# RWKV triangular solver: identity carried inside the masked blocks instead of seeded in the banks, and the b tokens turned before the first level

## The edit

The diagonal of the gram block, of the level masks and of the level-1 mask becomes one. p and t therefore come out complete from each level's matmuls, banks start anew at every level, and the identity matmuls of p fall away. VectorE now masks the gram block, adds the identity and makes p from it (six operations of 128x512), in place of two copies on ScalarE and four operations on VectorE. The product `r_c` moves behind the copies of t. `fill("tb")` moves ahead of level 1's `u`. VectorE's block split and shift of the gate tile (`ahead(23), mixed_with_last("g0")`) move behind the first level's mask. ScalarE's order is otherwise kept.

```diff
-        lev.append((row // (2 * s) == col // (2 * s)) & (row // s > col // s))
+        lev.append((row // (2 * s) == col // (2 * s)) & (row // s > col // s) | (row == col))
...
-    put("level1T", (row // 2 == col // 2) & (row < col))
+    put("level1T", (row // 2 == col // 2) & (row <= col))
...
-                for b in range(2):
-                    act.wait_ge(mix_pe.sem, mix_pe.at(l, f"gb{b}"))
-                    nc.scalar.activation(M1[:, 8 * b:8 * b + 8, 0, :], bank[4 + b][:].rearrange("p (g i) -> p g i", g=8),
-                                         ACT.Copy).then_inc(mix_act.sem, mix_act.step(f"m1_{b}"))
                 squares("qsq", 0, H, 2 * H, True)
...
+                upper = con("upper").rearrange("p (s i) -> p s i", s=2)
+                eyes = con("eyes").unsqueeze(1).to_broadcast((P, 8, C))
                 for b in range(2):
-                    dve.wait_ge(mix_act.sem, mix_act.at(l, f"m1_{b}"))
-                    V_.tensor_tensor(eight(pC, b), bank8(4 + b), con("level1T").unsqueeze(1).to_broadcast((P, 8, C)),
-                                     ALU.mult).then_inc(mix_dve.sem, mix_dve.step(f"p1a{b}"))
+                    dve.wait_ge(mix_pe.sem, mix_pe.at(l, f"gb{b}"))
+                    V_.tensor_tensor(M1[:, 8 * b:8 * b + 8, 0, :], bank8(4 + b), upper[:, 0:1, :].to_broadcast((P, 8, C)),
+                                     ALU.mult).then_inc(mix_dve.sem, mix_dve.step(f"m1a{b}"))
                 for b in range(2):
-                    dve.wait_ge(mix_dve.sem, mix_dve.at(l, f"p1a{b}"))
-                    V_.tensor_tensor(eight(pC, b), eight(pC, b), con("eyes").unsqueeze(1).to_broadcast((P, 8, C)),
-                                     ALU.add).then_inc(mix_dve.sem, mix_dve.step(f"p1_{b}"))
+                    m1 = M1[:, 8 * b:8 * b + 8, 0, :]
+                    dve.wait_ge(mix_dve.sem, mix_dve.at(l, f"m1a{b}"))
+                    V_.tensor_tensor(m1, m1, eyes, ALU.add).then_inc(mix_dve.sem, mix_dve.step(f"m1_{b}"))
+                for b in range(2):
+                    dve.wait_ge(mix_dve.sem, mix_dve.at(l, f"m1_{b}"))
+                    V_.tensor_tensor(eight(pC, b), M1[:, 8 * b:8 * b + 8, 0, :],
+                                     con("level1T").unsqueeze(1).to_broadcast((P, 8, C)),
+                                     ALU.mult).then_inc(mix_dve.sem, mix_dve.step(f"p1_{b}"))
                 scale("v1"), ahead(20), mixed_with_last("v1")
...
                 scale("v3"), ahead(22), mixed_with_last("v3")
-                per_chunk(lambda c: V_.tensor_tensor(grouped(AR[:, :, 1, :])[:, c], chunked(rT)[:, c],
-                                                     E_c[:, c, :, 1:C + 1],
-                                                     ALU.mult)).then_inc(mix_dve.sem, mix_dve.step("r_c"))
                 scale("g0")
                 for b in range(2):
                     dve.wait_ge(mix_pe.sem, mix_pe.at(l, f"ti{b}"))
                     V_.tensor_copy(eight(tC, b), bank8(b)).then_inc(mix_dve.sem, mix_dve.step(f"t0_{b}"))
-                ahead(23), mixed_with_last("g0")
-                upper = con("upper").rearrange("p (s i) -> p s i", s=2)
+                per_chunk(lambda c: V_.tensor_tensor(grouped(AR[:, :, 1, :])[:, c], chunked(rT)[:, c],
+                                                     E_c[:, c, :, 1:C + 1],
+                                                     ALU.mult)).then_inc(mix_dve.sem, mix_dve.step("r_c"))
...
                 masked_u(1)
+                ahead(23), mixed_with_last("g0")
...
                 tile("v1"), tile("v2"), tile("v3")
-                for b in range(2):
-                    pe.wait_ge(mix_dve.sem, mix_dve.at(l, f"p1_{b}"))
-                    pe.wait_ge(mix_dve.sem, mix_dve.at(l, f"pr_v{1 + b}"))
-                    ins = mm(bank[2 + b][:], ident, pC[:, 8 * b:8 * b + 8, :].rearrange("p g i -> p (g i)"),
-                             start=True, stop=False, skip_group_check=True)
-                    ins.then_inc(mix_pe.sem, mix_pe.step(f"tp{b}"))
                 tile("g0")
                 eyes = con("eyes")
                 for b in range(2):
+                    pe.wait_ge(mix_dve.sem, mix_dve.at(l, f"p1_{b}"))
                     pe.wait_ge(mix_dve.sem, mix_dve.at(l, ("pr_v3", "pr_g0")[b]))
                     for j in range(8):
-                        ins = both(bank[b][:, 64 * j:64 * (j + 1)], pC[:, 8 * b + j, :], eyes, j == 0, False,
-                                   skip_group_check=True)
+                        ins = both(bank[b][:, 64 * j:64 * (j + 1)], pC[:, 8 * b + j, :], eyes, True, True)
                     ins.then_inc(mix_pe.sem, mix_pe.step(f"ti{b}"))
...
+                fill("tb")
                 for k in LV:
                     for b in range(2):
                         pe.wait_ge(mix_dve.sem, mix_dve.at(l, f"t0_{b}" if k == 1 else f"tc{k - 1}_{b}"))
-                        if k == 1:
-                            pe.wait_ge(mix_dve.sem, mix_dve.at(l, "p1_1"))
                         for j in range(8):
                             g = 8 * b + j
                             ins = both(bank[4 + b][:, 64 * j:64 * (j + 1)], M1[:, g, 0, :], tC[:, g, :], True, True)
                         ins.then_inc(mix_pe.sem, mix_pe.step(f"u{k}_{b}"))
                     last = k == LEVELS
-                    if k == 1:
-                        fill("tb")
                     for b in range(2):
                         if b < len(FILLS[k]):
                             fill(FILLS[k][b])
...
-                                ins = both(bank[b][:, 64 * j:64 * (j + 1)], pC[:, g, :], uC[:, g, :], False,
-                                           k == LEVELS - 1, skip_group_check=True)
+                                ins = both(bank[b][:, 64 * j:64 * (j + 1)], pC[:, g, :], uC[:, g, :], True, True)
...
-                            ins = both(bank[2 + b][:, 64 * j:64 * (j + 1)], uC[:, g, :], pC[:, g, :], False, last,
-                                       skip_group_check=True)
+                            ins = both(bank[2 + b][:, 64 * j:64 * (j + 1)], uC[:, g, :], pC[:, g, :], True, True)
```

More of the change, by code:

```diff
@@ L221 @@
          + tile_steps("r0", "kkms", *newton("kk"), "kkw", "lc") + tile_steps("r1", "kk", "kk2", "a_c", "b_c") + tile_steps("r2")
-         + tile_steps("r3") + tile_steps("v0", "p1a0", "p1a1", "p1_0", "p1_1") + tile_steps("v1")
-         + tile_steps("v2", "kmod") + tile_steps("v3", "r_c") + ["pr_g0", "t0_0", "t0_1", "sh_g0"]
-         + pair("um1") + ["kss", "qkms"] + newton("qk") + ["rqs", "k_c", "tc1_0"] + pair("br") + ["tc1_1"]
+         + tile_steps("r3") + tile_steps("v0", "m1a0", "m1a1", "m1_0", "m1_1", "p1_0", "p1_1") + tile_steps("v1")
+         + tile_steps("v2", "kmod") + tile_steps("v3") + ["pr_g0", "t0_0", "t0_1", "r_c"]
+         + pair("um1") + ["sh_g0"] + ["kss", "qkms"] + newton("qk") + ["rqs", "k_c", "tc1_0"] + pair("br") + ["tc1_1"]
          + pair("um2") + ["kn", "kx", "tc2_0"] + pair("gk") + ["tc2_1", "qg"]
@@ L234 @@
                    "mu_k3", "lw", "kksq", "kv_e", "mu_r0", "ksq0", "qe0", "qe1", "E", "einv", "mu_r1", "ksq", "qsq0",
-                   "mu_r2", "mu_r3", "kf", "mu_v0", "m1_0", "m1_1", "qsq", "mu_v1", "mu_v2", "mu_v3", "mu_g0", "gs0"]
+                   "mu_r2", "mu_r3", "kf", "mu_v0", "qsq", "mu_v1", "mu_v2", "mu_v3", "mu_g0", "gs0"]
          + pair("tb") + pair("tv") + pair("pc1") + pair("tk") + pair("pc2") + pair("pc3")
@@ L239 @@
          + [f"yhi{4 + j}" for j in range(HP)] + ["rsq"])
-MIX_P = (["prm1", "prm", "rb", "latss", "latb", "peT", "z", "a", "kkss", "kkb", "gb0", "gb1", "tp0", "tp1", "ti0", "ti1"]
+MIX_P = (["prm1", "prm", "rb", "latss", "latb", "peT", "z", "a", "kkss", "kkb", "gb0", "gb1", "ti0", "ti1"] + pair("tb")
          + [x for k in LV for x in [f"u{k}_0", f"u{k}_1"]
-            + (pair("tb") if k == 1 else [])
             + [y for b in range(2) for y in (pair(FILLS[k][b]) if b < len(FILLS[k]) else [])
```

## What the kernel has to compute

```python
def step(state, inp):
    r_t, w_t, k_t, v_t, a_t, b_t = inp
    sa = jnp.einsum('bhvk,bhk->bhv', state, a_t)
    state = state * w_t[:, :, None, :] + sa[..., None] * b_t[:, :, None, :] + v_t[..., None] * k_t[:, :, None, :]
    return state, jnp.einsum('bhvk,bhk->bhv', state, r_t)
```

## Baseline

| | |
|---|---|
| time, median of 3 runs (lowest to highest) | 1171.42 us (1171.36 to 1176.49) |
| profiled execution, span | 1174.9 us |
| TensorE busy | 1150.5 us (98%) |
| VectorE busy | 799.6 us (68%) |
| ScalarE busy | 561.2 us (48%) |
| chain that ended last, TensorE's share | 83% |
| mean granted TensorE clock | 0.988 of full |

### Its profile

The page is one execution under the profiler, slowest core; times in us unless marked ns, Lnnn a source line. Parts: engine busy times, 40 slices in busy tenths (PEclk is TensorE's granted clock), DMA queues, the critical chain, the costliest instruction groups (busy, mean ns, idle before and its releaser), DMA issues.

```text
span 1174.9 us, 27231 instructions
## 1 busy us (share of the span) xinstructions
PE 1150.5 (98%) x10722; PEld 1062.9 (90%) x10724; DVE 799.6 (68%) x1462; ACT 561.2 (48%) x991; POOL 1.7 (0%) x10
## 2 busy tenths in 40 slices
PE   7999999999999999999999999999999999999998
PEld 6999999999978799999989999989999788999997
DVE  4666667888634976666686666677885468666665
ACT  4444444586333544444454444465843344444443
POOL 0000000000000000000000000000000000000000
PEclk8999999999998999999999999999999999999999
DMA  6666665744000366666556666666520014666663
GB/s 188 200 188 183 182 191 166 186 129 127 4 2 1 115 201 186 181 189 183 183 158 187 190 179 189 185 165 171 144 93 4 3 49 133 196 190 183 184 191 125
DMA packets 243958, 173.41 MB, mean 148 GB/s; under 512 B 14428, under 2 KB 228596, under 8 KB 243892
## 3 DMA queue, kind: packets, MB, share of 16 engines
q1 hardware_dynamic: 243892, 172.46, 50.1%
HBM read 171.39 MB, written 1.05 MB: 147 GB/s over the span
## 4 chain that ended last, share of the span: by engine, by line
PE 83%; DVE 10%; ACT 4%; issue 1%; DMA 1%; SPq 0%; ACTq 0%; DVEq 0%
PE bank L1347 23%; PE bank L1348 23%; PE bank L1349 22%; PE bank L1360 9%; DVE wlo L803 2%; DVE xlo L832 1%; PE bank L1354 1%; ACT whi L527 1%; PE bank L1486 1%; DMA raw<-in_ffn_w_gate_dram 1%; ACT work L642 0%; DVE xtok L1318 0%; PE bank L1485 0%; PE bank L1661 0%; DVE work L972 0%
## 5 line engine op out<-in xcount | busy, mean ns | idle before, releaser
L803 DVE TENSOR_TENSOR wlo<-raw,whi 128x1024 fp32r<-128x1024 f32 (+1 forms) x322 | 392.5, 1220 | 242.1 <-ACT whi L527 241.6
L1347 PE MATMUL bank<-xhi,whi 128*128 128x256 f32 x1696 | 484.3, 286 | 5.7 <-DVE xlo L832 4.9
L1348 PE MATMUL bank<-xlo,whi 128*128 128x256 f32 x1696 | 480.4, 283 | 0.0
L1349 PE MATMUL bank<-xhi,wlo 128*128 128x256 f32 x1696 | 480.3, 283 | 0.0
L527 ACT ACTIVATE whi<-raw 128x1024 fp32r<-128x1024 f32 (+1 forms) x322 | 338.7, 1052 | 291.6 <-PE bank L1349 261.4
L1347 PEld LDWEIGHTS bank<-xhi,whi 128*128 128x128 f32 x1696 | 325.5, 192 | 12.8 <-issue 7.4
L1348 PEld LDWEIGHTS bank<-xlo,whi 128*128 128x128 f32 x1696 | 325.7, 192 | 3.7 <-issue 0.5
L1349 PEld LDWEIGHTS bank<-xhi,wlo 128*128 128x128 f32 x1696 | 325.5, 192 | 0.0
L1347 PE MATMUL bank<-whi,hhi 128*128 128x512 f32 x352 | 138.7, 394 | 1.1 <-DVE hlo L918 1.0
L1348 PE MATMUL bank<-wlo,hhi 128*128 128x512 f32 x352 | 138.0, 392 | 0.0
L1349 PE MATMUL bank<-whi,hlo 128*128 128x512 f32 x352 | 137.0, 389 | 0.0
(11 more groups left out here) (222 smaller groups left out, 1038.0 us busy)
## 6 DMA issues: line engine op xcount, KB each, us to landing
raw<-in_ffn_w_gate_dram SPq DMA_DIRECT2D x88, 512.0 KB, 3.8
raw<-in_ffn_w_up_dram SPq DMA_DIRECT2D x88, 512.0 KB, 3.8
raw<-in_ffn_w_down_dram SPq DMA_DIRECT2D x88, 512.0 KB, 3.5
raw<-in_w_in_dram SPq DMA_DIRECT2D x32, 512.0 KB, 3.9
raw<-in_w_out_dram SPq DMA_DIRECT2D x16, 512.0 KB, 3.6
raw<-in_w_q_up_dram SPq DMA_DIRECT2D x4, 384.0 KB, 3.2
xtok<-in_x_dram SPq DMA_DIRECT2D x4, 256.0 KB, 5.3
raw<-in_w_in_dram SPq DMA_DIRECT2D x4, 256.0 KB, 4.1
```

The lines of the kernel that those rows point to most:

```text
L803: V_.tensor_tensor(wlo[:, b.slot, 0:width], raw[:, b.slot, 0:width], whi[:, b.slot, 0:width].bitcast(F32), ALU.subtract).then_inc(lo_ready, 1)
L1347: mm(out, hi, mhi, start=start, stop=False, **kw)
L1348: mm(out, hi, mlo, start=False, stop=False, **kw)
L1349: return mm(out, lo, mhi, start=False, stop=stop, **kw)
```

## On the chip

Change in run time: +0.93%.

The changed kernel takes 1185.88 us (median of 6 runs, 1184.19 to 1186.83). The kernel before takes 1174.81 us over 6 runs (1171.36 to 1178.19), the three on record before among them. The ratio is 1.0093, 95% interval 1.0077 to 1.0109: 11 us slower.

The account below looks back on a forecast made before the run. The prediction took TensorE to bound the solver, so its waits lengthen each layer: 3.7 us a layer, 7.5 us for two, on 1171.4 us gave 1179 us, range 1175.5 to 1184.

Parts of the forecast that it names:

- a queue order across three engines: Solver: gate shift goes behind level 1's mask, the tanh holds the tb copies, tv starts at 291.0 us, not 287.3.
- that of tb ahead of u: Solver level 1: tb's matmuls (1.97 us) run before u, tb done at 285.1 us and u at 287.1.
- The size of the wait: Before the turn of v in the solver: it starts 3.7 us later per layer, 7.5 us for two layers.
- the clock behind the wait: TensorE after a gap of nearly 4 us: may cost a little granted clock; unsized, only widening the range upward.
- The base: Time of the whole kernel before the change, to which the forecast loss is added: 1171.4 us.
- The identity matmuls' gain: Solver, TensorE: dropping them frees 1.88 us a layer, not kept because VectorE's scaled gate tile is awaited.
- The second turn of p: Solver: it waits for VectorE's scaled gate tile and starts within 0.3 us of before, near 282.2 us.
- The strongest way to no loss: Solver: VectorE leaves more room, so 1.88 us is gained before the wait: 1175.0 us; chance of within 0.5%: 0.20.

## Looking back

### Why the prediction was right in its cause and wrong in its size

**The main cause, as forecast: a queue order across three engines.** The change moves VectorE's shift of the gate tile behind the mask of level 1's product u. ScalarE's queue still has the gate's tanh, which needs that shift, ahead of the copies of the turned b tokens (tb), and TensorE may not turn v into the same banks before the copy. In the trace of the changed kernel ScalarE stands 6.77 us before the tanh in layer 0 and 7.49 in layer 1, and TensorE 3.80 us before the turn of v in each. With only the tanh moved behind the copies, the kernel took 1175.58 us, against 1185.88 for the change and 1174.81 for before. With only the shift moved in the kernel before, it took 1178.68 us, and TensorE waited 1.95 us a layer. Both say that the order, not the diagonal masks, the banks that start anew or VectorE's extra work, makes the loss. The second move that feeds the wait is that of tb ahead of u, which the prediction had in its sum: u, and with it the whole chain to the copy, starts 1.6 us later than with the shift alone moved. That is read from the starts; no run moved tb alone.

**The size of the wait: right.** The forecast was that the turn of v starts 3.7 us later per layer. Counted from the start of the gram block's matmuls, which open the solver's work in both kernels, it starts 3.6 us later in layer 0 (25.95 against 22.4 us). With TensorE kept busy with matmuls of zeros through the wait, the stretch from the gram block to the first score matmul took 3.50 and 3.46 us longer than before. Two layers make 7 us of the 11.

**The step that failed: the clock behind the wait.** The prediction's sum was 2 x 3.7 us, and it said only that a gap of nearly 4 us "may cost a little granted clock too", which widened the range and put nothing into the sum. It measured 2.5 us a layer. In layer 0 the granted clock is 0.50 from about 291 to 298 us, and TensorE works through the last 5.5 us of that: the turn of v's 64 matmuls start the next step 3.46 us later instead of 1.91, and level 1's 192 take 6.56 us (879.73 to 886.29, layer 1) instead of 5.60. With 16 matmuls of zeros in the idle stretch the clock stays at 1.00, the turn of v starts no earlier, and from there to the scores the solver takes 38.99 us instead of 41.5; that kernel takes 1180.5 us, 5.4 less than the change. This term belonged in the sum, at about 2 x 2.5 us: then 7.5 + 5 is 12.5 us, against 12.7 in the two solver stretches of the traces (of which 0.7 is a late u in layer 1, behind a gap whose cause was not found). The medians lie 11.1 us apart, the fastest runs of the two kernels 12.8 (1171.36 and 1184.19). The levels are as the Trainium skill, "TensorE: Matmul & The Clock Gate", Part 1, has them: the clock gate passes half or full clock and nothing between (the third level that the section names needs three busy cores on a die, and one core runs here), and idling returns it to half. The trace agrees: the 2 us stretches here read 1.00 and 0.50, with values between only where the change of level falls inside one.

**The base was also low.** The forecast stood on 1171.42 us, the median of three runs, two of which are faster than every one of the 22 timed later, whose median is 1174.81. That is 3.4 of the 6.9 us between the forecast of 1179 and the measured 1185.88. The forecast difference on the later base is 1182.3 us, 3.6 short of the measured time, and the missing clock, 5 us, makes up more than that. On that base the stated range, moved up by the 3.4 us, would have held the time with the clock still left out, so how far off the number was is in part the luck of three runs; the clock was missing from the sum on either base.

**The identity matmuls' gain, forecast as not kept: right.** They are gone, yet with the tanh out of the way the kernel is only level with before. (The 1.88 us that the prediction gives them is the modelled length of their line; by the starts the next matmul begins 1.31 us behind the first of them, at 276.97, so the gain at stake was smaller.) In the changed kernel TensorE instead waits 0.66 us for a weight split and 0.69 and 0.71 us for scaled tiles, all VectorE's; before, it waited 0.91 once. The second turn of p, the transpose that gives the solver its t, starts 17.26 us after the gram block, 17.48 before: 0.22 us earlier, where the prediction said within 0.3. That VectorE sets this is shown by moving another 1.22 us of its work to later, on top of the tanh: of the 1.40 us of waits for scaled tiles 0.33 is left and the turn of v starts 1.08 us earlier.

**The strongest way to no loss did not come.** It was that VectorE has room, so that the 1.88 us is gained ahead of the wait. VectorE had next to none: its six operations on the gram block and p take 3.6 us, where four took 2.4, and that used up nearly all of what moving the 1.42 us product r_c gave.

### What to carry to other kernels

ScalarE took its queue in order here: the copy of tb, whose matmuls had started before 287 us, ran at 291.94, behind the tanh. So when work that another queue needs is moved later, look at what stands behind its consumer there: here a tanh that nothing needed soon held a copy that TensorE needed at once, and the mending is to move the tanh, not the copy. When a wait on TensorE of several us is foreseen, price the half clock behind it too, from a stretch of the same trace at half clock. Removing matmuls from the busy TensorE paid nothing here, where another engine, VectorE, hands it the next operands.

### What the runs showed of the hardware that was not expected

- The same idle stretch need not have the same effect: with only VectorE's shift of the gate tile moved in the kernel before, TensorE idled 1.95 us in each layer; the clock stayed at 1.00 in layer 0 and fell in layer 1 (0.56 and 0.58 in the stretches from 870 to 874 us), which cost 1.5 us more there.
- Before's profiled execution had half the clock for some 10 us in the tail of layer 0 (366 to 376 us), right after 2 us in which the trace has TensorE busy throughout, though most of that is one line of 16 matmuls of two columns (363.96 to 365.66); it cost 4.5 us. The changed kernel's execution, and those of the four other kernels, ran the same tail at 1.00, with the same matmuls in it. Why it fell is not shown. A difference of this size between two traces may be none of the change's.
- The changed kernel (0.50 us) and the two kernels with the tanh moved (up to 1.41 us) show gaps on TensorE that the trace puts to "issue". They come in the first levels of the solver, mostly in layer 1, and the kernel before has none there. Their cause was not found.
